# Far-edge window blocks gathered in one bank and masked by a minimum on VectorE, in a sparse-attention decoder layer

### Which function is being tuned?

```
T, WINDOW, HEAD_DIM = 2048, 512, 64      # 16 query heads, 4 key/value heads, batch 8
s_w = q @ k_win^T - slope * (t - pos)
p_w = masked_softmax(s_w, (t - pos >= 0) & (t - pos < WINDOW) & (pos >= 0))
o_w = p_w @ v_win
# selected branch: the same with the 8 chosen blocks of 64 keys; compressed branch: 127 block keys,
# whose probabilities choose the blocks
o = gate_c * o_cmp + gate_s * o_slc + gate_w * o_w
# around it: projections of h = rmsnorm(x), the convolution mixer, merge gates, output projection
```

### What does the change do?

In the 12 groups with `tg` above 0, each window unit (one head) had five steps, four of whose key tiles carried an identity product. Now the unit's first step holds the four far-edge blocks alone, 4 x 128 columns, and the other four banks hold the rest, 512 columns each. The identity product is gone. VectorE takes, in place on the bf16 tile of exponentials (one of two tiles of its own, `Pl`), the minimum with a triangle of 3.38e38 and 0, two steps after the scores and ahead of its other work of that step. The values of that tile are multiplied eight steps behind its scores (seven for the last head), as the last of the unit, and the unit's sum is copied out there instead of at two steps behind its fifth step. The value products of the other steps stay two steps behind. Semaphore counts for values follow the new order (`pv`, `at`), and TensorE waits by name for the exponential of the far-edge step before it fills that bank again.

```diff
-    c["tri"] = np.where(k > t, 0.0, NEG).astype(np.float32)
+    c["tri"] = np.where(k > t, 3.38e38, 0.0).astype(np.float32)
...
+    def add_sliding(seg, G, hl):
+
+        nonlocal w, masked
+        acc, base = w % 2, n
+        step(seg, "w", G, hl, [(-4, 0, 0), (-3, 1, 1), (-2, 2, 2), (-1, 3, 3)], True, False, True, acc, masked, base + 4, base + (7 if hl == 3 else 8))
+        for pos, spans in enumerate(([(-1, 0, 2), (3, 3, 3)], [(0, 0, 3)], [(-2, 0, 1), (2, 2, 3)], [(-3, 0, 0), (1, 1, 3)])):
+            step(seg, "w", G, hl, spans, False, pos == 0, False, acc, None, n - 1, n + 2)
+        held[acc] = ("w", w)
+        w += 1
+        masked += 1
...
-            add(G, "w", G, hl, [(-1,), (0,), (-4, 1), (-3, 2), (-2, 3)] if tg else [(0,), (1, 3), (2,)])
+            if tg:
+                add_sliding(G, G, hl)
+            else:
+                add(G, "w", G, hl, [(0,), (1, 3), (2,)])
...
+    Pls = [ar("Pl%d" % i, [128, 512], BF16) for i in range(2)]
...
-                k0, lo = p.kt * 128, s.kind == "w" and 0 <= p.r + 4 <= 3
+                k0 = p.kt * 128
...
-                if lo:
-                    mm = tensor.matmul(bank[:, c1 - 128:c1], ident[:, :], tri[:, :], start=False, stop=True)
...
+        if s.low is not None:
+            tensor.wait_ge(s_low, s.low + 1)
+        P, acc = probs(s), PS[3 + s.acc]
...
         for s in STEPS:
+            if s.n >= 3 and STEPS[s.n - 3].low is not None:
+                tensor.wait_ge(s_exp, s.n - 2)
...
-            if s.n >= 2:
-                pe_pv(STEPS[s.n - 2])
+            for v in VALUES.get(s.n, ()):
+                pe_pv(v)
...
+    def dve_low(s):
+        vector.wait_ge(s_exp, s.n + 1)
+        vector.tensor_tensor(probs(s).rearrange("p (i t) -> p i t", i=4), probs(s).rearrange("p (i t) -> p i t", i=4),
+                             tri[:, :].unsqueeze(1).to_broadcast([128, 4, 128]), op=ALU.min).then_inc(s_low, 1)
...
         for n in range(2, N_STEPS + 2):
+            if n in LOWS:
+                dve_low(LOWS[n])
```

More of the change, by code:

```diff
@@ L108 @@
 JOB_BANKS = 3
-Step = namedtuple("Step", "n kind G g tg hl pieces width first last c w acc before")
+Step = namedtuple("Step", "n kind G g tg hl pieces width lead first last c w acc before low pv at")
 Piece = namedtuple("Piece", "kt r lo hi off")
@@ L120, in _plan_steps, with step @@
 def _plan_steps():
-    segs, n, c, w = {}, 0, 0, 0
+    segs, n, c, w, masked = {}, 0, 0, 0, 0
     held = {}
-    def step(seg, kind, G, hl, rs, first, last, acc):
+    def step(seg, kind, G, hl, spans, lead, first, last, acc, low, pv, at):
         nonlocal n
@@ L129, in step @@
         pieces, off = [], 0
-        for r in rs:
-            lo, hi = (0, 3) if kind == "c" else (max(0, r), min(3, r + 4) if kind == "w" else 3)
+        for r, lo, hi in spans:
             pieces.append(Piece(4 * tg + r, r, lo, hi, off))
@@ L134, in step @@
         segs.setdefault(seg, []).append(
-            Step(n, kind, G, G // 4, tg, hl, tuple(pieces), off, first, last, c, w, acc, held.get(acc) if first else None))
+            Step(n, kind, G, G // 4, tg, hl, tuple(pieces), off, lead, first, last, c, w, acc,
+                 held.get(acc) if first else None, low, pv, at))
         n += 1
-        if last:
-            held[acc] = (kind, c if kind == "c" else w)
     def compressed(seg, G, hl, acc):
         nonlocal c
-        step(seg, "c", G, hl, (0,), True, True, acc)
+        step(seg, "c", G, hl, ((0, 0, 3),), True, True, True, acc, None, n, n + 2)
+        held[acc] = ("c", c)
         c += 1
@@ L149, in add @@
         for pos, rs in enumerate(banks):
-            step(seg, kind, G, hl, rs, pos == 0, pos == len(banks) - 1, acc)
+            step(seg, kind, G, hl, [(r, max(0, r), 3) for r in rs], pos == 0, pos == 0, pos == len(banks) - 1, acc, None, n, n + 2)
             if nxt is not None and pos == (0 if len(banks) == 3 else 2):
                 compressed(seg, nxt, hl, 1 - acc)
+        held[acc] = (kind, w)
         w += 1
+    def add_sliding(seg, G, hl):
[7 more added lines that the diff above has]
+        masked += 1
     for hl in range(4):
@@ L249 @@
         if _s.kind == "w" and _s.last:
-            _at = max(_s.n + 2, JOB["n", _s.G, 0].n + 1) if _s.tg else _s.n + 2
+            _at = max(_s.at, JOB["n", _s.G, 0].n + 1) if _s.tg else _s.at
             assert _at < [q.n for q in SEGS[_seg] if q.kind == "s" and q.hl == _s.hl][0]
             SELS.setdefault(_at, []).append(_s)
+VALUES, LOWS = {}, {}
+for _s in STEPS:
+    if _s.low is not None:
+        LOWS[_s.n + 2] = _s
+for _s in sorted(STEPS, key=lambda q: q.pv):
+    VALUES.setdefault(_s.at, []).append(_s)
+assert [s.pv for n in sorted(VALUES) for s in VALUES[n]] == list(range(N_STEPS)) and max(VALUES) == N_STEPS + 1
 TAIL = [(half, cp, 2 * half + i, 2 * cp + e) for half in range(2) for cp in range(4) for i in range(2) for e in range(2)]
@@ L413, in build_nc @@
     s_pb, s_pbe, s_cm, s_hid, s_c2, s_kcv = [sem(n) for n in ("pebias_mm", "pebias", "cmp_mm", "cmp_hid", "cmp2_mm", "KCVC")]
-    s_S, s_exp, s_pv, s_O = [sem(n) for n in ("scores", "exp", "pv", "O_unit")]
+    s_S, s_exp, s_low, s_pv, s_O = [sem(n) for n in ("scores", "exp", "low_masked", "pv", "O_unit")]
     s_oc, s_r1, s_r2, s_ci, s_im = [sem(n) for n in ("O_cmp", "csum", "crecip", "cimp", "impacc")]
@@ L643, in pe_scores @@
         else:
-            if s.kind == "s" and s.first:
+            if s.kind == "s" and s.lead:
                 tensor.wait_ge(s_nq, 4 * s.G + s.hl + 1)
@@ L652, in pe_scores, with probs @@
                 if t1 > t0 + d:
-                    mm = tensor.matmul(bank[:, c0 + d:c1], K[0:102, k0:k0 + 128], Q[0:102, s.hl, t0 + d:t1], start=True, stop=not lo)
+                    mm = tensor.matmul(bank[:, c0 + d:c1], K[0:102, k0:k0 + 128], Q[0:102, s.hl, t0 + d:t1], start=True, stop=True)
                 if up:
                     mm = tensor.matmul(bank[:, c0:c0 + 128], K[:, k0:k0 + 128], Q[:, s.hl, t0:t0 + 128], start=True, stop=True)
-                if lo:
-                    mm = tensor.matmul(bank[:, c1 - 128:c1], ident[:, :], tri[:, :], start=False, stop=True)
         mm.then_inc(s_S, 1)
+    def probs(s):
+        return Pbs[s.n % 4] if s.low is None else Pls[s.low % 2]
     def pe_pv(s):
         tensor.wait_ge(s_exp, s.n + 1)
-        P, acc = Pbs[s.n % 4], PS[3 + s.acc]
+        if s.low is not None:
+            tensor.wait_ge(s_low, s.low + 1)
+        P, acc = probs(s), PS[3 + s.acc]
         if s.before:
@@ L693, in pe_attention @@
         for s in STEPS:
-            if s.G < 15 and s.kind == "w" and s.first and s.hl == 0:
+            if s.n >= 3 and STEPS[s.n - 3].low is not None:
+                tensor.wait_ge(s_exp, s.n - 2)
+            if s.G < 15 and s.kind == "w" and s.lead and s.hl == 0:
                 tensor.wait_ge(l_q[(s.G + 1) % 4], 16 * 2 * ((s.G + 1) // 4 + 1))
                 tensor.wait_ge(s_q, 4 * (s.G + 2))
-            if s.kind == "w" and s.first and s.hl == 0:
+            if s.kind == "w" and s.lead and s.hl == 0:
                 tensor.wait_ge(s_k, 4 * s.g + s.tg + 1)
@@ L703, in pe_attention @@
                 next(dense)
-            if s.n >= 2:
-                pe_pv(STEPS[s.n - 2])
-        pe_pv(STEPS[-2])
-        pe_pv(STEPS[-1])
+            for v in VALUES.get(s.n, ()):
+                pe_pv(v)
+        for n in (N_STEPS, N_STEPS + 1):
+            for v in VALUES[n]:
+                pe_pv(v)
     def tail_bank(m):
@@ L865, in act_attention @@
             scalar.wait_ge(s_S, s.n + 1)
-            P, bank = Pbs[s.n % 4], PS[s.n % 3]
+            P, bank = probs(s), PS[s.n % 3]
             scalar.activation(P[:, 0:s.width], bank[:, 0:s.width], AF.Exp).then_inc(s_exp, 1)
@@ L979, in dve_selection @@
         if w.tg == 0:
-            vector.wait_ge(s_pv, w.n + 1)
+            vector.wait_ge(s_pv, w.pv + 1)
             vector.memset(Q[64:96, w.hl, tcols(0)], 0.0).then_inc(s_nq, 1)
@@ L1056, in dve_cmp @@
         c, acc = s.c, PS[3 + s.acc][:, 0:388].rearrange("p (i c) -> p i c", i=4)
-        vector.wait_ge(s_pv, s.n + 1)
+        vector.wait_ge(s_pv, s.pv + 1)
         if s.G >= 3:
@@ L1121, in dve_attention @@
                 pos += 1
[L1122 to L1126, removed]
+            for s in VALUES.get(n, ()):
+                if s.kind == "c":
+                    dve_cmp(s)
+                elif s.last:
+                    dve_unit(s)
             for w in SELS.get(n, ()):
```

### What does the profiler show before the change?

One profiled execution on the slowest core, in us unless ns is written; L12 is line 12 of the kernel. 1 busy time (PEld: TensorE's weight loads), 2 busy tenths in 40 slices (PEclk: granted clock), 3 DMA queues, 4 the chain that ended last, 5 costly groups with the idle time before them and its releaser, 6 DMA issues.

```text
span 1080.6 us, 27761 instructions; the slowest of 8 cores (1076.7 to 1080.6 us)
## 1 busy us (share of the span) xinstructions
PE 1043.0 (97%) x9497; PEld 626.9 (58%) x9644; DVE 554.0 (51%) x1144; ACT 682.3 (63%) x1323; POOL 282.3 (26%) x337
## 2 busy tenths in 40 slices
PE   6899999999999999999999989999999999999997
PEld 4567766666666665666666656666554444444443
DVE  4844665554555553566545356657443323633237
ACT  5756778887778888877888767787751112411123
POOL 1200325150553250371623073444134000000000
PEclk9999999999999999999999999999999999999999
DMA  8973100021300201140200026130547906900006
GB/s 283 258 127 55 33 23 6 27 46 40 63 7 22 46 22 31 42 76 27 46 22 7 28 46 112 42 50 16 114 92 173 174 16 149 297 22 1 1 1 234
DMA packets 56609, 77.73 MB, mean 72 GB/s; under 512 B 21433, under 2 KB 40921, under 8 KB 56218
## 3 DMA queue, kind: packets, MB, share of 16 engines
q1 hardware_dynamic: 46682, 50.10, 16.2%
q0 software_dynamic: 9792, 25.84, 14.7%
HBM read 80.79 MB, written 16.78 MB: 90 GB/s over the span
## 4 chain that ended last, share of the span: by engine, by line
PE 92%; issue 2%; DVE 2%; ACT 2%; DMA 1%; SPq 0%; DVEq 0%; ACTq 0%
PE psb L760 20%; PE psnw L523 14%; PE psb L653 13%; PE psb L681 9%; PE psb L523 6%; PE psb L489 5%; PE psnw L489 4%; PE psb L730 4%; PE psnw L510 3%; PE psb L656 3%; PE psnw L498 2%; PE psb L510 2%; PE psnw L730 1%; ACT s_Pb L867 1%; PE psb L642 1%
## 5 line engine op out<-in xcount | busy, mean ns | idle before, releaser
L867 ACT ACTIVATE s_Pb<-psb 128x512 bf16<-128x512 f32 (+1 forms) x928 | 493.1, 580 | 143.1 <-PE psb L653 56.1
L681 PEld LDWEIGHTS psb<-s_V,s_Pb 128*128 128x128 bf16 x3296 | 196.4, 97 | 119.9 <-issue 10.0
L681 PE MATMUL psb<-s_V,s_Pb 128*128 128x65 bf16 x3296 | 239.9, 193 | 2.7 <-DVE s_impt L1071 2.3
L653 PE MATMUL psb<-s_Q,s_KS 102*128 102x512 bf16 (+3 forms) x576 | 192.1, 346 | 0.0
L523 PE MATMUL psnw<-s_hT,s_wc 128*128 128x512 bf16 x646 | 169.6, 380 | 3.2
L1235 POOL TENSOR_TENSOR s_prod<-s_O_st,s_coef 128x768 f32<-128x768 f32 x64 | 97.6, 1524 | 275.2 <-DVE s_coef L1103 275.2
L760 PE MATMUL psb<-s_hT,s_wt 128*128 128x512 bf16 x501 | 119.9, 379 | 0.7
L653 PE MATMUL psb<-s_Q,s_KW 102*128 102x384 bf16 (+2 forms) x384 | 99.9, 287 | 0.6 <-issue 0.6
L523 PEld LDWEIGHTS psnw<-s_hT,s_wc 128*128 128x128 bf16 x704 | 64.8, 97 | 55.5 <-issue 0.7
L1092 DVE COPY s_O_st<-psb 128x260 f32<-128x260 f32 x128 | 54.3, 425 | 76.4 <-PE psb L681 75.3
L760 PEld LDWEIGHTS psb<-s_hT,s_wt 128*128 128x128 bf16 x512 | 50.0, 98 | 60.2
(11 more groups left out here) (159 smaller groups left out, 1568.2 us busy)
## 6 DMA issues: line engine op xcount, KB each, us to landing
s_xt<-x SPq DMA_DIRECT2D x16, 512.0 KB, 17.5
s_wc<-w_conv POOLq DMA_DIRECT2D x32, 256.0 KB, 6.3
s_wt<-w_tail POOLq DMA_DIRECT2D x16, 512.0 KB, 17.3
s_xr<-x SPq DMA_DIRECT2D x16, 512.0 KB, 6.3
out<-s_os SPq DMA_DIRECT2D x15, 512.0 KB, 4.1
s_wa<-w_att POOLq DMA_DIRECT2D x11, 512.0 KB, 6.0
scr_a<-s_oas SPq DMA_DIRECT2D x32, 128.0 KB, 1.9
scr_b<-s_obt SPq DMA_DIRECT2D x16, 256.0 KB, 2.4
```

The lines of the kernel that those rows point to most:

```text
L653: mm = tensor.matmul(bank[:, c0 + d:c1], K[0:102, k0:k0 + 128], Q[0:102, s.hl, t0 + d:t1], start=True, stop=not lo)
L681: mm = tensor.matmul(acc[:, i * 65:(i + 1) * 65], P[:, at:at + 128], V2s[s.g % 2][:, p.kt, vb, :], start=(s.first and p.off == 0 and i == ...
L867: scalar.activation(P[:, 0:s.width], bank[:, 0:s.width], AF.Exp).then_inc(s_exp, 1)
```

### How fast was the old version?

| | before |
|---|---|
| time, median of three runs (lowest to highest) | 1082.22 us (1081.95 to 1083.29) |
| profiled execution | 1081.63 us, span of the slowest core 1080.6 us |
| TensorE busy | 1043.0 us, 97% |
| ScalarE busy | 682.3 us, 63% |
| VectorE busy | 554.0 us, 51% |
| GpSimd busy | 282.3 us, 26% |
| chain that ended last | TensorE 92%, ScalarE 2%, VectorE 2% |
| granted TensorE clock, by core | 0.995 to 0.999 |

### Faster or slower?

New time over old: 1.0062, so slower.

The changed kernel took 1088.83 us (median of four runs, 1088.04 to 1089.57) against 1082.36 us before: a ratio of 1.0062 with a 95% interval of 1.0049 to 1.0074. It is slower by 6.5 us. Executions in which the cores of one die had a lower granted clock (1119 to 1241 us) are left out of every time and ratio.

A forecast was written before the change was run, and what follows sets the result against it. The prediction took TensorE, busy 99.05 of 100 us in a typical attention stretch, to bound the kernel where the change acts. It summed 1082.2 - 11 + 1.5 to 1072.7 us, with a range of 1069.5 to 1077.5.

The forecast's parts named there:

- All of the identity products lie on TensorE's path: Removing 192 identity products from TensorE's chain, at 0.055 to 0.06 us each, saves 10.6 to 11.5 us.
- The score matmuls in the new order cost nothing: In a window unit, 14 score matmuls replace eleven over the same score columns; nothing was counted for them.
- The value products only change places: The value products of the attention are only reordered; no time was counted for it.
- The six steps hide the minimum, and it takes VectorE 763 ns at most; 1 to 2 us come back: VectorE's 48 minima, at most 37 us, are hidden; delayed dense banks and ScalarE's load together return 1 to 2 us.
- The other side: Minima delay dense banks and accumulator copies; TensorE waits 0.3 us in each of 48 units, giving 1086 us; slower: chance 0.03.

### Why was the prediction wrong?

**The cause of the outcome.** Leaving out the identity products does save 8.0 us, but the rest of the change loses nearly twice as much. VectorE's copies give the accumulator banks back later, and TensorE stands until they do: on the slowest core its waits for these copies grew from 4.1 to 14.1 us between 130 and 800 us. Two parts of the change do this: the far-edge values, multiplied eight steps behind their scores, and the 48 minima on VectorE. Added in this order, each costs about as much as the saving. Time from the first exponential to the end, median core:

| step | us | change |
|---|---|---|
| the kernel before | 989.9 | |
| its identity products left out | 981.9 | -8.0 |
| with the new order of banks, values of the far edge six steps behind, no minimum | 982.3 | +0.4 |
| the same with those values eight steps behind | 988.4 | +6.1 |
| the same with the minimum, which is the changed kernel | 996.5 | +8.1 |

The second and third rows are 1075.3 and 1075.1 us in whole time, the fourth 1086.3, the changed kernel 1088.8, the kernel before 1082.4. The fourth has single late cores, which stay unexplained; the span of the median core over all executions, 1079.6, 1070.9, 1072.1, 1078.6 and 1086.3 us for the five rows, gives nearly the same steps as the table. The two losses are not independent. With the values six steps behind, the minimum costs 14.3 us (996.6 less 982.3), since TensorE then waits for the minimum itself, 8.7 us in the slowest core in place of 1.2; and with the minimum in the kernel, the values six steps behind gain nothing (996.6 against 996.5). Only with both taken back does the saving come through.

**"All of the identity products lie on TensorE's path."** Right in kind, too large in size by a third or more. I took 10.6 to 11.5 us from the chain, 0.055 to 0.06 us each; left out alone, they gave 8.0 us, 42 ns each. In groups 13 and 15 the full 55 ns came through (0.88 us for 16 products), in the other groups less. Why was not tried; the exponentials on ScalarE, which are 5.8% of the chain in the stretch from 559 to 569.5 us, may take the rest.

**"The score matmuls in the new order cost nothing."** Nearly: 0.4 us from the first exponential, 1.2 us by the spans of the median core, where the cores of one execution lie 2 us apart.

**"The value products only change places."** This is the step that failed first: it put the hand-over of the accumulator bank at nothing. The products take as long as before, but a unit's sum ends with the last of them, and its bank is free only when VectorE has copied it. Moving the last four of each unit by one or two steps moved the copy as well, and that cost 6.1 us. VectorE works through a fixed list, and in groups 3, 7 and 11 a step later in that list meant behind the third tap of the convolution's filter: in group 3 the copy began at 231.93 us, and TensorE stood idle 1.44 us for it. With no minimum in the kernel at all the selected phase of each of the three groups was still 1.5 to 1.9 us longer than before. With values six steps behind and no minimum it was 0.1 us longer. The copy alone was never moved ahead of the taps, so how much is its place in the list and how much the first tap, which was also longer there (1.67 against 0.55 us), stays open.

**"The six steps hide the minimum, and it takes VectorE 763 ns at most; 1 to 2 us come back."** The first part held, though the last head of a group has only five steps: between 130 and 800 us TensorE waited 1.2 us in all for the masked tile. The rest is a term that was mis-sized: the minima cost 8.1 us. They took 894 ns on average on the slowest core, and up to 1714 ns, because they fall into the window phases, which is when GpSimd combines the branches of the group before. Where one began behind a GpSimd operation it ended 0.28 us past that operation's end; alone it took 416 to 422 ns. The Trainium skill states in SBUF — State Buffer, section "Who interferes with whom", that a VectorE instruction with two SBUF inputs contends with a GpSimd instruction that reads SBUF, that the port pair which they share is an exclusive lock, and that the issue order decides which of them blocks. The trace agrees in that the later one is held up, but 0.28 us is less than the 0.42 us that a minimum takes alone, so not all of its work came after GpSimd's end.

Of the 8.1 us, 6.4 fall from group 13 on, where the most convolution units lie. In the window phase of group 14 VectorE was busy 11.16 of 14.70 us before, and 14.76 of 16.40 after: an engine that is busy 51% over the span had little room there. In the nine other groups, where VectorE was busy 5.3 to 10.7 us of window phases of 14.9 to 17.1 us, such minima cost 1.7 us in all. How much of the 8.1 us is the collision with GpSimd stays open. With GpSimd held back until the minima were done, except in group 15, they averaged 448 ns, and VectorE was busy only 11.8 of 15.0 us in that phase of group 14. The phases that became shorter gave back 4 us, but those into which GpSimd's work moved lost 2.5 us, and the kernel was still at 1087.0 us, 1.8 us less. Nor is it the collision with the minima alone: in groups 13 and 14 minima of 0.42 us still left the window phases 0.7 and 0.9 us longer than without any. Where in its step the minimum stands hardly matters: last instead of first gave 1089.3 us.

**The other side.** The sentence on how the time could end slower, with the minima holding up the copies and TensorE waiting 0.3 us in each of the 48 units, 1086 us, named half of the mechanism that came true: the copies were late, but by the moved values too, and most of the waits fell into a few groups. I gave slower a chance of 0.03, because I weighed VectorE by its mean busy share, and looked neither at which operations stand ahead of a copy nor at who uses the bank next.

### What carries over to other kernels?

When work that ends an accumulation is moved by a step, follow the bank on: who copies it out, what stands ahead of that copy in that engine's fixed order, and which matmul needs the bank next. Without the minima, most of the 6.1 us came from three of twelve groups, where the copy slipped behind a chain of taps; in most of the others the later step cost next to nothing. Moving an operation from the busiest engine to one with 45% idle time did not pay here, because that idle time did not lie where the operations fell; look at both engines, and at GpSimd, in the stretch in which the operation would run.

### What did the runs show of the hardware?

A VectorE minimum of two SBUF operands (128 x 512 bf16) took 416 to 422 ns when GpSimd was idle, and up to 1714 ns when a GpSimd multiplication of 128 x 768 f32 (1.47 us) had begun just before it. A filter tap with one tensor operand (128 x 512 f32) showed the same spread, 539 to 1662 ns, median 548; the long ones had a GpSimd operation running beside them.

An identity product of 128 columns that takes 0.055 to 0.06 us in the chain gave back 42 ns when it was left out, 192 times over: 55 ns in two of the twelve groups, 29 to 46 ns in the others.
